# Gate products spread over the last dilated heads, and the second feed-forward's norm applied to its products

### What does this kernel compute?

```python
def rmsnorm(x, g):
    y = xf * lax.rsqrt(jnp.mean(jnp.square(xf), axis=-1, keepdims=True) + EPS)
    return (y * g.astype(jnp.float32)).astype(x.dtype)

def half_ffn(x, pre_g, post_g, w_gate, w_up, w_down):
    h = rmsnorm(x, pre_g)
    u = jax.nn.silu(h @ w_gate) * (h @ w_up)
    return x + 0.5 * rmsnorm(u @ w_down, post_g)

def merge_branches(x, o_a, o_b, g_a, g_b, post_g, w_proj_a, w_proj_b, w_out):
    y = (g_a * (o_a @ w_proj_a) + g_b * (o_b @ w_proj_b)) @ w_out
    return x + rmsnorm(y, post_g)
...
    x = half_ffn(x, p['ffn1_pre_g'], ...)
    h = rmsnorm(x, p['mix_pre_g'])
    qa, ka, va, logf, qb, kb, vb, ga, gb = in_projection(h, p['w_in'], p['b_f'])
    o_a = fox_sample(qa, ka, va, logf, cache_k, cache_v, cache_logf, page_table)
...
    x = merge_branches(x, o_a, o_b, ga, gb, p['mix_post_g'], p['w_proj_a'], p['w_proj_b'], p['w_out'])
    x = half_ffn(x, p['ffn2_pre_g'], ...)
```

### Which lines change?

The 16 gate products are put into other parts: heads 0 to 2 have 14 of them with some parts free, and the last two are at (3, 0) and (3, 1). The chunks of gates get seven raw places instead of three: the ring, `prob[:, 1]` and three places over the first head's keys. The sampled tokens' softmax rows use banks 2 and 3, the banks of scores, instead of 0 and 1, and come one part later, the third step of them at (3, 1) instead of (2, 7); the products with values are at (3, 3) and (3, 5). The loads of the wide chunks still wait for the last gate product.

In the second feed-forward `h4` is now the split of the residual times the gain, without the reciprocal root. The sum of squares for that root runs on TensorE after the first gate and up products, and VectorE multiplies each pair of gate and up products by the reciprocal root before the silu. The sums of squares of the two post norms run one matmul at a time between the products they belong to.

```diff
 CH = 1024
 RING = 3
 MORE_RAW, MORE_SPLIT = 5, 4
+GATE_RAW = 4
...
     near = [("value", "b", 1, t) for t in range(3, 9)]
     gates = [("gates", n) for n in range(2 * KD)]
     fill = {(0, part): near[2 * part:2 * part + 2] for part in range(3)}
-    fill.update({(0, part): gates[part - 4:part - 3] for part in range(4, 8)})
-    fill.update({(1, part): gates[4 + part:5 + part] for part in range(8)})
-    fill.update({(2, part): gates[12 + part:13 + part] for part in range(4)})
+    gate_at = [(0, part) for part in range(4, 8)] + [(1, part) for part in (0, 1, 3, 4, 5, 7)] + [(2, part) for part in (0, 2, 4, 6)]
+    fill.update({at: [gate] for at, gate in zip(gate_at + [(3, 0), (3, 1)], gates)})
     after = {(0, 3): [("own_products",), ("sample_tokens",)],
              (1, 0): [("sample_products", 0)], (1, 2): [("sample_keys", 0)], (1, 3): [("sample_next", 1)],
              (1, 6): [("sample_products", 1)], (2, 0): [("sample_keys", 1)], (2, 1): [("sample_load", b) for b in range(NB)],
-             (2, 4): [("sample_rows", 0)], (2, 5): [("sample_rows", 1)], (2, 6): [("sample_exps",)],
-             (2, 7): [("sample_rows", 2)], (3, 1): [("sample_values", 0), ("sigmoids",)],
-             (3, 3): [("sample_values", 1)]}
+             (2, 5): [("sample_rows", 0)], (2, 6): [("sample_rows", 1)], (2, 7): [("sample_exps",)],
+             (3, 1): [("sample_rows", 2)], (3, 3): [("sample_values", 0)], (3, 4): [("sigmoids",)], (3, 5): [("sample_values", 1)]}
     parts = len(DTILES[::2])
     for h in range(HPG):
...
             if n >= WIDE_FROM:
                 old = [(WIDE_FROM + k) % RING for k in range(RING)]
                 slot = (list(range(RING, RING + more)) + old)[(n - WIDE_FROM) % (RING + more)]
+            elif n >= GATES_FROM:
+                place = GATE_PLACES[n - GATES_FROM]
+                slot = RING + more + "nabc".index(place) if place in "nabc" else (GATES_FROM + int(place)) % RING
             self.slot.append(slot)
             self.before.append(last.get(slot))
...
 
         dead_h = Place(-(-(H0 + 3 * ROW) // 32) * 32, Z0)
         raw_of = [w_raw[:, n, :] for n in range(RING)] + [dead_h(f"w_raw{n}", [P, CH], F32)[:, :] for n in range(MORE_RAW)]
+        raw_of += [prob[:, 1, :]] + [Place(K0 + 4 * CH * n, K0 + 4 * CH * (n + 1))(f"w_gate_raw{n}", [P, CH], F32)[:, :]
...
             eng.wait_ge(emptied["act"], PRODUCTS["mix_row", (c1 - 1) // QUART].empty)
 
 
-        on_sq, on_sum, on_root, on_rinv, on_normed, on_x, on_hi, h4_ready = (S("own_" + n) for n in (
-            "squares", "sums", "roots", "recips", "normed", "x", "high", "h_ready"))
-
-        OWN_FREED = [("out", 0), ("out", 1), ("down2", 0)]
+        on_sq, on_sum, on_root, on_rinv, on_x, on_hi, h4_ready = (S("own_" + n) for n in (
+            "squares", "sums", "roots", "recips", "x", "high", "h_ready"))
+
+        OWN_FREED = [("out", 0), ("out", KD - 1), ("down2", 0)]
+        SECOND_SUM = [s for s in PRODUCTS if s[0] in ("gate2", "up2")][KD - 1]
+        both_scaled = S("own_both_scaled")
         on_scaled, on_post = S("own_scaled"), S("own_post_normed")
         OWN_HALVES = [slice(0, KD // 2), slice(KD // 2, KD)]
...
                 act.activation(root_o[:, 0:1], eps_c[:, 0:1], ACT.Sqrt)
             act.activation(sq_own[:, m, :], y_f[:, m, :], ACT.Square).then_inc(on_sq, 1)
             act.activation(y_f[:, m, :], y_f[:, m, :], ACT.Copy, scale=gains[:, gain, m:m + 1]).then_inc(on_scaled, 1)
+
+        def pe_own_sum(pe, n, k):
+            pe.wait_ge(on_sq, KD * n + k + 1)
+            return pe.matmul(own_sum(n), ones[:, :], sq_own[:, k, :], start=(k == 0), stop=(k == KD - 1))
 
         def own_kinds(n):
...
+                pe.wait_ge(sc_read, HPG * len(DCHUNKS))
                 pe.wait_ge(s_new, 1)
                 pe.wait_ge(s_rows, 1)
                 for pg in range(NPAGE):
-                    pe.transpose(ps[0:RA, 0, 256 + pg * P:256 + (pg + 1) * P], s_a[:, pg, :, :].rearrange(FLAT), ident[:, :])
-                pe.transpose(ps[0:RA, 1, 3 * (P + NB):3 * (P + NB) + NB], sn_a[:, :, :].rearrange(FLAT), ident[0:NB, 0:NB])
+                    pe.transpose(ps[0:RA, 2, 256 + pg * P:256 + (pg + 1) * P], s_a[:, pg, :, :].rearrange(FLAT), ident[:, :])
...
                     sp.wait_ge(mm_done, PRODUCTS["gates", 2 * KD - 1].n + 1)
                     sp.wait_ge(sc_read, HPG * len(DCHUNKS))
+                if n == GATES_FROM:
+                    sp.wait_ge(ptl_done, turned_upto("a", NHA - 1))
+                if n == GATES_FROM + GATE_PLACES.index("a"):
+                    sp.wait_ge(sc_read, piece_no(1, len(DCHUNKS) - 1) + 1)
                 if before is not None:
...
-                        if not post:
-                            for k in range(KD):
-                                act.wait_ge(on_x, 1 + k // (KD // 2))
-                                act.activation(sq_own[:, k, :], x_own[:, k, :], ACT.Square).then_inc(on_sq, 1)
-                        act.wait_ge(on_sum, n + 1)
-                        act.activation(root_o[:, :], own_sum(n), ACT.Sqrt, bias=eps_c[:, 0:1], scale=1.0 / D
-                                       ).then_inc(on_root, 1)
-                        if not post:
+                        if post:
+                            act.wait_ge(on_sum, n + 1)
+                            act.activation(root_o[:, :], own_sum(n), ACT.Sqrt, bias=eps_c[:, 0:1], scale=1.0 / D
+                                           ).then_inc(on_root, 1)
+                        else:
                             for part in range(2):
-                                act.wait_ge(on_normed, 1 + part)
+                                act.wait_ge(on_scaled, KD + 1 + part)
                                 act.activation(h4[:, OWN_HALVES[part], 0, :], y_f[:, OWN_HALVES[part], :], ACT.Copy
                                                ).then_inc(on_hi, 1)
+                            for k in range(KD):
+                                act.activation(sq_own[:, k, :], x_own[:, k, :], ACT.Square).then_inc(on_sq, 1)
                 elif kind == "gate2":
                     f = step[1]
...
-                    act.wait_ge(emptied["dve"], PRODUCTS["gate2", f].empty)
+                    if f == 0:
+                        act.wait_ge(on_sum, 2)
+                        act.activation(root_o[:, :], own_sum(1), ACT.Sqrt, bias=eps_c[:, 0:1], scale=1.0 / D
+                                       ).then_inc(on_root, 1)
+                    act.wait_ge(both_scaled, f + 1)
                     act.activation(g2[:, f % 4, :], g2[:, f % 4, :], ACT.Silu).then_inc(g2_done, 1)
                 elif kind == "high2":
...
                                                   .broadcast_to([P, KD // 2, NO]), ALU.mult).then_inc(on_scaled, 1)
+                        if not post:
+                            for part in range(2):
+                                at = OWN_HALVES[part]
+                                dve.wait_ge(on_hi, part + 1)
+                                dve.tensor_tensor(h4[:, at, 1, :], y_f[:, at, :], h4[:, at, 0, :].bitcast(F32),
+                                                  ALU.subtract).then_inc(h4_ready, 1)
+                            continue
                         dve.wait_ge(on_root, n + 1)
                         dve.reciprocal(rinv_o[:, :], root_o[:, :]).then_inc(on_rinv, 1)
...
                 elif kind == "own_norms":
-                    for n, gain, post in own_kinds(step[1]):
-                        pe.wait_ge(emptied["dve"], PRODUCTS[OWN_FREED[n]].empty)
-                        for k in range(KD):
-                            pe.wait_ge(on_sq, KD * n + k + 1)
-                            last = pe.matmul(own_sum(n), ones[:, :], sq_own[:, k, :], start=(k == 0), stop=(k == KD - 1))
-                        last.then_inc(on_sum, 1)
+                    pe_own_sum(pe, 2 * step[1], KD - 1).then_inc(on_sum, 1)
+                elif kind == "own_square" and step[2]:
+                    pe_own_sum(pe, 0 if step[1] == "out" else 2, step[2] - 1)
+                elif step == ("silu2", 0):
+                    pe.wait_ge(emptied["dve"], PRODUCTS[OWN_FREED[1]].empty)
+                    for k in range(KD):
+                        last = pe_own_sum(pe, 1, k)
+                    last.then_inc(on_sum, 1)
                 elif kind in ("gate2", "up2"):
                     pe_ready(pe, step)
                     if step == ("gate2", 0):
+                        pe.wait_ge(h4_ready, 2)
+                    if step == SECOND_SUM:
                         pe.wait_ge(on_root, 2)
-                        pe.wait_ge(h4_ready, 2)
                     pe_own(pe, step, KD, lambda k: h4[:, k, :, :], P)
...
```

More of the change, by code:

```diff
@@ L56 @@
 MORE_RAW, MORE_SPLIT = 5, 4
+GATE_RAW = 4
+GATE_PLACES = "n012n012abcn012a"
 LOOK_AHEAD = 5
@@ L421 @@
 WIDE_FROM = CHUNK_NO["proj_a", 0]
+GATES_FROM = CHUNK_NO["in", COL_GA]
 HCH = CH // 2
@@ L641, in build @@
```

(59 more changed lines are left out.)

### Where does the old version spend its time?

The page is one execution under the profiler, slowest core; times in us unless marked ns, Lnnn a source line. Parts: engine busy times, 40 slices in busy tenths (PEclk is TensorE's granted clock), DMA queues, the critical chain, the costliest instruction groups (busy, mean ns, idle before and its releaser), DMA issues. The chain is left out here.

```text
span 1347.9 us, 17496 instructions; the slowest of 8 cores (1334.7 to 1347.9 us)
## 1 busy us (share of the span) xinstructions
PE 1236.3 (92%) x6574; PEld 1048.4 (78%) x6574; DVE 807.0 (60%) x1259; ACT 546.2 (41%) x1002; POOL 277.0 (21%) x300
## 2 busy tenths in 40 slices
PE   2999989999999999999989999989999987779997
PEld 1777767787878777878778788778888876769997
DVE  5675564555555465645536896756444483667874
ACT  3535233231323131322235655544332443567773
POOL 4600114231313132222310001000012351401100
PEclk9899999999999999999989998989998987779999
DMA  6222210202212121111035242322225546547881
GB/s 214 70 86 71 63 32 32 75 32 76 80 34 99 48 68 47 65 47 63 32 104 192 64 98 84 93 92 87 65 66 147 172 146 196 169 128 226 286 263 70
DMA packets 43119, 137.55 MB, mean 102 GB/s; under 512 B 7809, under 2 KB 11594, under 8 KB 41916
## 3 DMA queue, kind: packets, MB, share of 16 engines
q1 hardware_dynamic: 32144, 113.27, 26.2%
q0 software_dynamic: 5472, 11.85, 3.3%
q10 hardware_dynamic: 5420, 11.31, 2.8%
HBM read 134.02 MB, written 5.91 MB: 104 GB/s over the span
## 5 line engine op out<-in xcount | busy, mean ns | idle before, releaser
L786 DVE TENSOR_TENSOR w_lo<-w_raw,w_hi 128x1024 fp32r<-128x1024 f32 (+2 forms) x247 | 265.0, 1086 | 125.5 <-ACT w_hi L778 119.8
L778 ACT ACTIVATE w_hi<-w_raw 128x1024 fp32r<-128x1024 f32 (+2 forms) x247 | 218.1, 901 | 110.7 <-PE ps L861 75.4
L859 PE MATMUL ps<-h,w_hi 128*128 128x512 f32 (+3 forms) x480 | 190.0, 396 | 17.7 <-DVE w_lo L786 10.2
L861 PE MATMUL ps<-h,w_lo 128*128 128x512 f32 (+3 forms) x480 | 187.4, 390 | 0.0
L860 PE MATMUL ps<-h,w_hi 128*128 128x512 f32 (+3 forms) x480 | 187.3, 390 | 0.0
L786 DVE TENSOR_TENSOR w_lo<-factor_sums,w_hi 128x512 fp32r<-128x512 f32 x72 | 49.8, 691 | 154.1 <-ACT w_hi L778 153.8
L859 PEld LDWEIGHTS ps<-h,w_hi 128*128 128x128 f32 x480 | 91.9, 191 | 42.4 <-DVE w_lo L786 15.1
L892 PE MATMUL ps<-block,w_hi 128*128 128x512 f32 x288 | 114.5, 398 | 9.3 <-DVE product_sums L1012 9.3
L2367 DVE TENSOR_TENSOR acc<-acc,ps 128x512 f32<-128x512 f32 x144 | 94.5, 684 | 39.2 <-PE ps L861 39.2
L778 ACT ACTIVATE w_hi<-factor_sums 128x512 fp32r<-128x512 f32 x72 | 44.3, 626 | 178.6 <-PE ps L861 93.6
L894 PE MATMUL ps<-block,w_lo 128*128 128x512 f32 x288 | 113.9, 396 | 0.0
(11 more groups left out here) (365 smaller groups left out, 2641.7 us busy)
## 6 DMA issues: line engine op xcount, KB each, us to landing
w_raw<-w_chunks SPq DMA_DIRECT2D x207, 512.0 KB, 4.4
x_again<-x_t ACTq DMA_DIRECT2D x4, 1024.0 KB, 8.6
x_quarter<-x_t ACTq DMA_DIRECT2D x3, 1024.0 KB, 16.6
w_raw<-w_chunks SPq DMA_DIRECT2D x8, 384.0 KB, 4.8
buf_b<-cache_b POOLq DMA_DIRECT2D x4, 512.0 KB, 3.8
h_scaled<-bias_rows POOLq DMA_DIRECT2D x14, 128.0 KB, 4.1
cache_rows<-cache_b ACTq DMA_DIRECT2D x4, 384.0 KB
x_quarter<-x_t SPq DMA_DIRECT2D x1, 1024.0 KB, 16.2
```

Of the source, the lines that this page charges most:

```text
L778: last = act.activation(dst(hi_of), src, ACT.Copy)
L786: last = dve.tensor_tensor(dst(lo_of), src, dst(hi_of).bitcast(F32), ALU.subtract)
L859: pe.matmul(out, hi, r_hi, start=(first and n == 0), stop=False, skip_group_check=not (first and end))
L861: last = pe.matmul(out, lo, r_hi, start=False, stop=(end and n == tiles - 1), skip_group_check=not (first and end))
```

### How fast was the old version?

| | us |
|---|---|
| time, median of 3 (1351.29 to 1429.94) | 1374.96 |
| time of the profiled execution | 1349.68 |
| its span, slowest core | 1347.9 |
| span of the fastest core | 1334.7 |
| TensorE busy (share of the span) | 1236.3 (92%) |
| VectorE busy | 807.0 (60%) |
| ScalarE busy | 546.2 (41%) |
| GpSimd busy | 277.0 (21%) |
| mean granted TensorE clock, slowest core | 0.952 |

### What happened to the run time?

Run time went up by 1.6%.

The changed kernel is slower: the ratio of its time to that of the kernel before is 1.0161, with a 95% interval of 1.0109 to 1.0213. Its four times have a median of 1375.53 us, the kernel before now stands at 1364.20 us (four times); both medians include executions in which one die ran at a lower clock, which the ratio leaves out. The profiled execution took 1371.30 us, against 1349.68 before.

The account below looks back on a forecast made before the run. TensorE, busy for 92% of the span, was taken to bound the kernel; 13 us (heads) + 1 (seam) - 3 (later loads) = 11 us less than 1350, about 1339 us, range 1322 to 1360 us.

Parts of the forecast that it names:

- TensorE keeps its pace in the second feed-forward: Second feed-forward: VectorE, at 8.2 of 10 us, gets 22 more multiplies of perhaps 0.35 us without slowing TensorE.
- the dilated heads gain 10 us: Dilated heads: 13 us saved from two waits and a higher clock, less 3 us for later projection chunk loads.
- The rival named in the prediction: VectorE falls behind (8 us), late chunks stall TensorE, clock stays low: about 1360 us; slower by over 2% got 0.07.
- 5.5 us out of the chain: Seam before the second feed-forward: sum of squares (3.82), reciprocal (0.98) and multiply (0.71) leave the chain.
- 2.2 us back as matmuls among the products: Second feed-forward: the eight sum-of-squares matmuls come back at about 0.28 us each.
- 2 us for the post sums: Two post sums, now between the products, no longer hide behind the last eviction: 1 us each.
- about 1 us kept: Seam: what remains of the 5.5 us after the returning matmuls and the post sums.
- 13 us gained: Dilated heads: the 5.8 us wait covered, about half of 7.2 us saved, and 4 us from the clock.
- the 5.8 us wait for the sampled tokens' rows: Dilated heads: a gate product and a turn between the rows' softmax and their transposes should cover TensorE's 5.8 us wait.
- half of 7.2 us of waits for evictions: Dilated heads: spacing the gate products should save about half of TensorE's 7.2 us waiting for bank evictions.
- 4 us by a higher clock: Heads, 1130 to 1160 us: 25.6 us of work at clock 0.50; full clock saves at most half, 4 taken.
- 3 us for later loads: Projection chunks are loaded later and their splits may hold up the last turns: a loss of 3 us.

### Why was the prediction wrong?

1339 us was forecast and a gain of 0.8%; the kernel became 1.6% slower, 1371.30 us in the profiled execution, above the 1360 us at which the range ended. Two steps failed: that TensorE keeps its pace in the second feed-forward, which is most of the loss, and that the dilated heads gain 10 us.

**The main cause: a loop between ScalarE and VectorE in the second feed-forward.** The prediction said that TensorE would keep its pace there although VectorE gets 22 more multiplies. It did not. The change makes ScalarE's silu wait until VectorE has evicted the up product and multiplied the pair; VectorE's next low halves of weights (its part of splitting a chunk) in turn wait for high halves that ScalarE writes behind that silu. A pair of gate and up products takes 4.76 us instead of 3.71, over 22 pairs 23 us, and the gate, up and down stages took 25.3 us longer (84.1 to 100.4 and 40.6 to 49.6). Part of that is not the rounds themselves: after the 3.9 us that TensorE waited for the last `u` in the down stage, it worked 5.35 us at a granted clock of 0.50, where the clock had been 1.00 (an estimate of its cost: 2.7 us). With this wait moved alone, from the gate product to the up product, in the kernel before and with no work added, the kernel took 1.0126 of its time and a pair 4.29 us. With the norm's part of the change alone, and the heads as before, it took 1.0154. With the silu issued one product later in the changed kernel, the stages lost 3.1 us instead of 25.3 and the kernel took 1.0011 of the time before.

The Trainium skill, "PSUM — Partial Sum Buffer", section "Engine vs sequencer instructions", says that the queues of ScalarE, VectorE and GpSimd are "strict FIFO". The traces agree: high halves, which need nothing from the silu, stood behind it while it waited for VectorE, 20 times and 38.5 us in all.

**The rival named in the prediction had the right place and the wrong mechanism.** It said that VectorE would fall behind under the extra multiplies. With the multiplies alone, which nothing waited for, the kernel took 1.0002 of its time, with VectorE busy 49.16 of 50 us; in the changed kernel VectorE was busy 7.17 of 10 us and idle for ScalarE in each round. The multiply does cost when it lies inside the loop: 4.76 against 4.29 us a pair is 0.47 us, its own length of 0.43 and little else.

**The seam was foreseen about right.** Forecast were 5.5 us out of the chain between the output product and the first gate product, 2.2 us back as matmuls among the products, 2 us for the post sums that no longer hide behind an eviction, and about 1 us kept. Measured: the chain is 5.2 us shorter (11.9 to 6.7) and the stretch from the first projection to the first gate product 4.0 us, and, with the silu late, there are 2.0 us more in the gate and up stage and 1.1 us more in the down stage. The stretch after the down products was 0.7 us shorter (10.4 against 11.1), but 0.3 us of that is scatter: kernels in which it was not changed took 10.7 to 10.8 us there. So 1.2 to 1.6 us was kept. That the 2.0 and 1.1 us are the sums was not tested by itself.

**The heads were foreseen wrong.** Forecast were 13 us gained (the 5.8 us wait for the sampled tokens' rows, half of 7.2 us of waits for evictions, and 4 us by a higher clock), less 3 us for later loads. With the heads' part alone the kernel took 1.0034 of its time, some 4.6 us more. The two waits did shrink, to 1.7 and 2.1 us in the changed kernel, 9.2 us together. What the prediction left out is the wait of a mix (probabilities times values) for the transposes of its probabilities. A part of a head that lost its gate product has less between the two, and on the slowest core that wait grew from 4.4 to 12.1 us (1050 to 1215 us), 7.7 us of the 9.2; over all cores it was 2.9 to 6.8 us before and 7.1 to 12.4 after. The 4 us of a higher clock did not come either: on the slowest core the clock between 1100 and 1150 us was 0.74 before and 0.73 after. With the heads' part alone, three of eight cores took 119 to 121 us for the heads, against 110.2 to 114.5 before, with a mean clock of 0.72 to 0.76 there and 0.81 to 0.84 on the other five. One such core, of 119.3 us, was also seen with the heads as before, among 32; with the new heads it was 9 of 24. That these stretches follow from single long waits is argued from the traces (one core idled 3.5 us up to 1087.4 us and then ran at 0.50 for over 20 us) and not shown: another idled 2.3 us and was back at the full clock 8 us later. The 3 us for later loads did not show in the stage of the projections, which took 50.8 us up to the first gate product with the heads' part alone as before; whether the splits of these chunks hold up the last turns was not separated.

### What carries over to other kernels?

Before a wait is put into an engine's queue, look at what stands behind it in that queue and who needs that: if it is the engine waited for, the two work in turns, and the time of a round is the sum of both halves, however idle each looks. The cure here was the place of the waiting instruction, one step later, rather than less work. A busy share does not tell: a VectorE at 98% cost nothing here, and one at 72% was half of the loop that cost most of 25 us.

The Trainium skill, "Perfetto Trace Analysis", section "Identifying the Most-Contended Engine", has the engine with the highest occupancy optimized first, and judges TensorE by its arithmetic rate and the busy share of its weight loads, rather than by that of its matmuls. By the weight loads too TensorE was this engine in both kernels: its weight loads were busy for 78% of the span before and 77% after, VectorE for 60% and 59%. What had to be followed was the gap on it, back through a VectorE and a ScalarE that were each idle part of the time.

### What did the runs show of the hardware that was not expected?

VectorE at 49.16 of 50 us busy kept pace with TensorE with no measurable loss (ratio 1.0002, 0.9982 to 1.0021). Its low half of `u` (128x130) took 0.56 us in that kernel and 0.28 us in the kernel before, so its busy time is not all work that was added.

A wait of TensorE is paid twice when the clock falls behind it: in the down stage 3.9 us idle were followed by 5.35 us of work at 0.50.

One program gave two kinds of cores: with the heads' part alone, three cores spent 119 to 121 us in the heads, at a mean granted clock of 0.72 to 0.76, and five 109 to 113 at 0.81 to 0.84. The total of a core's waits does not tell them apart: the two that were compared waited 8.8 us (121.1 us for the heads) and 11.7 us (109.7) for turned probabilities. A forecast that adds up waits of one core cannot see this; the slowest of eight sets the time.
